# A decoder trunk on one core: the order of the first four half-blocks of the output projection

## What was changed

The first four halves, (0,0), (0,1), (1,0) and (1,1), are computed side by side in three passes over the merged blocks: all four halves for k = 0 to 5, then all four for k = 6, then all four for k = 7. Block b = 1 of the output goes to `pair[3]` in place of `pair[1]`. The other 12 halves run as before. Waits: before the first pass for 6 merged blocks, before the second for 7, before the third for 8.

```diff
+def pair_of(i, k):
+
+    return 3 if i % 3 == 1 and k == 1 else k % 2
...
                 i = 3 * l + 1
-                for b, a in order_of(i):
+
+                def out_product(b, a, ks):
+                    return product(pe, pair[pair_of(i, b)][:, a, 0:HALF], AT_OUT + b, columns(merged_hi, a),
+                                   columns(merged_lo, a), [(k, k) for k in ks], ks[0] == 0, ks[-1] == KD - 1)
+
+                pe.wait_ge(x_done, 16 * (i + 1))
+                for ks in (range(KD - 2), (KD - 2,), (KD - 1,)):
+                    for b, a in order_of(i)[:4]:
+                        if (b, a) == (0, 0):
+                            pe.wait_ge(merged_done, 8 * l + ks[-1] + 1)
+                        if a == 0:
+                            pe.wait_ge(w_split, l * TILES + AT_OUT + b + 3)
+                        mm = out_product(b, a, ks)
+                        if ks[-1] == KD - 1:
+                            mm.then_inc(proj_ready, 1)
+                for b, a in order_of(i)[4:]:
                     if a == 0:
                         pe.wait_ge(w_split, l * TILES + AT_OUT + b + 3)
-                    pe.wait_ge(x_done, nth(i, b - 2, a) if b >= 2 else 16 * (i + 1))
+                    pe.wait_ge(x_done, nth(i, b - 2, a))
                     for k in range(KD):
-                        if b == 0 and a == 0:
-                            pe.wait_ge(merged_done, 8 * l + k + 1)
-                        mm = product(pe, pair[b % 2][:, a, 0:HALF], AT_OUT + b, columns(merged_hi, a),
-                                     columns(merged_lo, a), [(k, k)], k == 0, k == KD - 1)
+                        mm = out_product(b, a, (k,))
...
-                dve.scalar_tensor_tensor(xk, pair[k % 2][:, a, 0:HALF], scale, xk, ALU.mult, ALU.add).then_inc(x_done, 1)
+                dve.scalar_tensor_tensor(xk, pair[pair_of(i, k)][:, a, 0:HALF], scale, xk, ALU.mult, ALU.add).then_inc(x_done, 1)
```

## The computation

```
x = x + 1/2 * swiglu(rms_norm(x, ffn1_norm), ffn1_w_gu, ffn1_w_down)
h = rms_norm(x, mix_norm)
...                                  # z = h @ w_in; attention, gated DeltaNet, HGRN2 -> branches
mg = sigmoid(m_g.reshape(B, T, 3, D_MODEL))
merged = sum(mg[:, :, i] * (branches[i] @ wb[offs[i]:offs[i + 1]]) for i in range(3))
x = x + merged @ w_out
x = x + 1/2 * swiglu(rms_norm(x, ffn2_norm), ffn2_w_gu, ffn2_w_down)
```

## Where the time went without the edit

| | us |
|---|---|
| median of 3 runs | 3154.96 (3149.23 to 3158.53) |
| the profiled execution's own time | 3162.23 |
| its span in the profile | 3160.4 |
| TensorE busy | 2978.3 (94%) |
| VectorE, ScalarE, GpSimd busy | 1130.3, 1116.3, 1129.7 |
| mean granted TensorE clock | 0.963 |

### One profiled run, no edit

How to read it: one execution, slowest core, us unless ns; L and a number is a source line. 1 busy time by engine, 2 the same in 40 slices (tenths; PEclk the granted TensorE clock), 3 DMA queues, 4 the chain that set the end, 5 groups by cost and what they waited for, 6 DMA issues and landing times.

```text
span 3160.4 us, 68819 instructions
## 1 busy us (share of the span) xinstructions
PE 2978.3 (94%) x28868; PEld 2520.7 (80%) x28868; DVE 1130.3 (36%) x2372; ACT 1116.3 (35%) x1951; POOL 1129.7 (36%) x663
## 2 busy tenths in 40 slices
PE   7999999987889999999999999899878899999998
PEld 6888877657778887888888887775677788888887
DVE  4222332744364335222232224236343733452210
ACT  4333332452224233333243323324513332343332
POOL 3344431433122443344434444214231223434344
PEclk9999997998899999999999999979988999999999
DMA  4333340100122232323333333311001222323333
GB/s 161 124 131 101 96 144 23 54 21 15 54 101 88 94 123 79 102 93 99 107 116 116 135 96 121 103 36 47 28 2 66 96 101 90 123 86 96 103 95 120
DMA packets 83997, 283.36 MB, mean 90 GB/s; under 512 B 13378, under 2 KB 22466, under 8 KB 81346
## 3 DMA queue, kind: packets, MB, share of 16 engines
q1 hardware_dynamic: 82066, 273.21, 26.7%
q10 hardware_dynamic: 1712, 6.94, 0.6%
HBM read 265.01 MB, written 15.09 MB: 89 GB/s over the span
## 4 chain that ended last, share of the span: by engine, by line
issue 55%; POOL 22%; PE 17%; DVE 3%; ACT 1%; POOLq 1%; DMA 0%; DVEq 0%; ACTq 0%; SPq 0%
POOL w_lo L2193 21%; PE pair L2244 5%; PE pair L409 2%; PE pair L420 1%; PE pair L446 1%; PE pair L299 1%; PE pair L2217 1%; PE pair L395 1%; PE pair L1069 1%; PE pair L355 1%; DVE arena L1396 1%; PE pair L1071 1%; DVE arena L1493 0%; PE pair L1059 0%; PE pair L331 0%
## 5 line engine op out<-in xcount | busy, mean ns | idle before, releaser
L2193 POOL TENSOR_TENSOR w_lo<-raw,w_hi 128x1024 f16<-128x1024 f32 x451 | 992.7, 2212 | 1751.0 <-ACT w_hi L2189 1733.8
L2217 PE MATMUL pair<-h_hi,w_hi 128*128 128x260 f16 x4192 | 1150.5, 274 | 3.3 <-ACT mixed L484 1.9
L2217 PE MATMUL pair<-h_hi,w_lo 128*128 128x260 f16 x4192 | 1149.8, 274 | 0.0
L2217 PE MATMUL pair<-h_lo,w_hi 128*128 128x260 f16 x4192 | 1149.8, 274 | 0.0
L2217 PE MATMUL pair<-arena,w_hi 128*128 128x260 f16 x4096 | 688.7, 275 | 8.4 <-DVE arena L2817 8.4
L2189 ACT ACTIVATE w_hi<-raw 128x1024 f16<-128x1024 f32 x452 | 463.8, 1051 | 338.1 <-PE pair L2217 207.8
L2217 PE MATMUL pair<-arena,w_lo 128*128 128x260 f16 x2048 | 563.0, 275 | 0.0
L2217 PEld LDWEIGHTS pair<-h_hi,w_hi 128*128 128x128 f16 x4192 | 410.7, 98 | 83.5 <-issue 27.0
L2217 PEld LDWEIGHTS pair<-h_hi,w_lo 128*128 128x128 f16 x4192 | 410.4, 98 | 55.5
L2217 PEld LDWEIGHTS pair<-h_lo,w_hi 128*128 128x128 f16 x4192 | 410.6, 98 | 54.3
L2217 PEld LDWEIGHTS pair<-arena,w_hi 128*128 128x128 f16 x4096 | 401.7, 98 | 64.0 <-DVE arena L2817 9.5
(11 more groups left out here) (444 smaller groups left out, 3200.2 us busy)
## 6 DMA issues: line engine op xcount, KB each, us to landing
raw<-in_w_up SPq DMA_DIRECT2D x180, 512.0 KB, 3.5
raw<-in_w_z SPq DMA_DIRECT2D x84, 512.0 KB, 3.5
raw<-in_w_dn SPq DMA_DIRECT2D x64, 512.0 KB, 3.6
raw<-in_w_mg SPq DMA_DIRECT2D x48, 512.0 KB, 3.7
raw<-in_w_dn SPq DMA_DIRECT2D x32, 384.0 KB, 3.1
raw<-in_w_wb SPq DMA_DIRECT2D x24, 512.0 KB, 3.5
raw<-in_w_out SPq DMA_DIRECT2D x16, 512.0 KB, 3.4
arena<-in_slc_pages SPq DMA_DIRECT2D x32, 128.0 KB, 3.2
```

The lines of the kernel that those rows point to most:

```text
L2193: e.tensor_tensor(w_lo[s % 4], raw[s % 2], w_hi[s % 4], ALU.subtract).then_inc(w_split, 1)
L2217: mm = pe.matmul(out, w[s % 4][:, kw, :], xx(kx), start=(first and i == 0 and p == 0), stop=(last and i == len(ks) - 1 and p == 2))
```

## Timing with the edit

Run time stayed within half a per cent, down by 0.42%.

The changed kernel takes 3139.84 us (median of 11 runs, 3134.15 to 3148.17) against 3154.96 us before (median of 11 too, 3149.23 to 3158.53). The ratio is 0.9958, 95% interval 0.9947 to 0.9968: a saving of 13.3 us (0.0042 x 3155), between 10.1 and 16.7 us.

What follows compares the result with a forecast made beforehand. TensorE was taken to bound the kernel. Waits of 8.4 us plus 4.6 us of clock gave 13.0 us, less 0.8 us for a new wait: 12.2 us saved, 3143 us, range 3136 to 3150.

Steps and rivals of the forecast that it cites:

- The cover: Projection's first pass: 72 matmuls, 7.8 us, would end near 1186.4, after block 7 is there at 1185.4.
- The idle time, 8.4 us: TensorE's four waits for late merged blocks, two per layer, would all go, saving 8.4 us.
- The clock, 4.6 us: With no idle time at the seam, TensorE's clock should not fall behind it, saving about 4.6 us in all.
- The new wait, 0.8 us: Half (2,0) would wait for VectorE to add (0,0) to x: 0.4 us per layer, a cost.
- VectorE catches up with the burst: After four halves finish within 1 us, later halves take TensorE 2.6 us each, VectorE's work about 1.3 us.
- The saving is kept: The norm and feed-forward behind the projection depend on TensorE's end, so the 12.2 us should be kept.
- the strongest rival: TensorE waits through the burst, 5.2 us a layer, and the clock falls again: 3157 us; chance of slower 0.04.

## Looking back

### Why the prediction was right

**The main cause.** TensorE had stood idle twice per layer while the last two of the eight merged blocks were split (8.4 us in four waits), and then ran for some us at the lower of its two clock levels. The change gives it 72 matmuls that need only the first six blocks, so both go. In the trace, from the merge's last product to the first matmul of the next feed-forward, the two layers took 101.3 us before and 88.9 us after, 12.4 us less. With the same order of matmuls but a first wait for all eight blocks, the kernel took 3159.67 us: the gain was gone, with 13.5 us of idle time and a granted clock of 0.50 behind it.

- *The cover.* The prediction said that the first pass of 72 matmuls would end 1.0 us after the last block was ready. It ended 1.2 us after (1181.8 against 1180.6), and no wait for a merged block was left. Right.
- *The idle time, 8.4 us.* Right: these waits left the list. With only two halves side by side 3.8 us stayed, where 4.4 us had been expected for 36 matmuls of cover, and the kernel took 3144.39 us.
- *The clock, 4.6 us.* Right in kind and size. The kernel before with extra matmuls in its waits, so that only the clock could gain, was 4.3 us shorter in the stage, at a granted clock of 1.00 behind the waits where it had been 0.60. Its median fell by 10.1 us, with an interval down to 4.4 us; that surplus lies outside the stage, where the granted clock was higher too (0.968 over the whole kernel, 0.965 before), and its cause is open. The idle time, the clock as measured by this kernel and the new wait make 8.4 + 4.3 - 0.7 = 12.0 us of the stage's 12.4 us.
- *The new wait, 0.8 us.* The prediction put a wait of 0.4 us per layer at the first half that reuses a bank, since VectorE's first addition comes 1.2 us after the first half ends and the other three halves cover 1.0 us. Those two figures give 0.2 us, and no working stands for the 0.4 us. It measured 0.33 us per layer, 0.7 us in all: the wait was foreseen, but that its size came out close is in part luck.
- *VectorE catches up with the burst.* This step was mis-sized. About 1.3 us per half was forecast for addition, square and sum; while GpSimd split a weight tile one of the sums took 1.94 us, and the third addition started 4.4 us after the first, 2.2 us per half. That is still less than TensorE's 2.65 us. TensorE waited for none of these later additions (the closest was done 1.0 us ahead of its need), so the step held in its effect, and the strongest rival, TensorE waiting through the whole burst (3157 us), did not come about.
- *The saving is kept.* Right: behind the stages nothing took it back; the stretch after the second stage is 366.6 us long before and after.

The forecast sum was 12.2 us and 3143 us; the stage gave 12.4 us, and the medians 15.1 us with an interval of 10.1 to 16.7 us. The stage's 12.4 us lie within that interval. What the medians show beyond the stage comes from stretches that the change does not touch (in the two traces 4.8 us before the first stage), and no cause for it is shown. One figure was a little off without harm: 0.108 us per matmul came from 74 matmuls in 8 us, but that count takes in two that reach over the stretch's edges. 72 start in it, which is 0.111 us each, as the starts of groups of three show after (1174.10 and 1174.43).

That the gain comes from the other bank pair was ruled out: with the banks changed alone the kernel took 3153.73 us, ratio 1.0.

### What to carry to other kernels

Where the last operand blocks of a product come late, run several output blocks side by side over the blocks that are there; how many is a sum (time to the last operand over the matmul time per output block), limited by free PSUM banks, with one more look at what the outputs' simultaneous end does to the engine that frees the banks. A short stall on TensorE can cost more than its length: read the granted clock and the number of matmuls in the stretches behind it. Measure such a change between two landmarks around the stage as well as by medians, as whole executions here scattered by as much as the change was worth.

### What the runs showed of the hardware

**A short stall had a price after it, and a shorter one had none.** After waits of 2.18 and 2.03 us, with three matmuls between them, the granted clock fell for some us in both layers of the kernel before. After 0.19 and 1.70 us, with six matmuls between them, it did not fall. The idle time alone does not decide it: in the feed-forward behind the stage, where TensorE was busy for 3.43 and 3.44 us of 5 us, the granted clock of the next 5 us was 0.66 in the kernel with two halves side by side and 1.00 in the changed kernel. After one wait of 6.75 us, 23 matmuls took 4.80 us at 0.50, which is the lower level, 1.2 GHz, of 2.4. The starts of groups of three lie 0.333 us apart at full clock (1174.10, 1174.43 in the timeline after) and 0.65 us at half (1176.80, 1177.45 in the kernel that waits for all): 0.111 and 0.217 us per matmul of 260 columns. The Trainium skill, TensorE: Matmul & The Clock Gate, section Back-to-back issue gap, gives for the isolated gap N / 2.4 + 2.5 ns at the full level and N / 1.2 at the lower, which makes 110.8 and 216.7 ns for N = 260; these traces agree with both, each matmul here having its own weight load.

**Useless work can pay.** 80 extra matmuls put where TensorE would have waited made the stage 4.3 us shorter, by the clock alone: the granted clock behind them was 1.00 where it had been 0.60.

**The late operand's own work was slow beside a neighbour's.** The last two low splits on VectorE took 4.07 us together in the changed kernel's trace (1176.53 to 1180.60), while GpSimd split two weight tiles from 1175.10 to 1180.04. Of the 16 low splits of `merged`, which took 0.69 to 2.62 us each, one of the shortest (at 1168.89) ran while GpSimd was idle. A sum of squares took 0.43 us at 1185.24 with GpSimd idle, and 1.94 us at 1186.71, beside a weight split from 1186.23 to 1188.36. The Trainium skill, GPSIMD Engine Reference, section Specifications, says that GpSimd's interfaces to SBUF are shared with VectorE, with contention where a VectorE instruction has two SBUF inputs, as these subtractions have. The traces agree in that the long ones lie beside GpSimd's work; no run took GpSimd's work away from there, so the cause of the 4.07 us is argued, not shown. Nor is it the whole delay: block 6 is split only after block 7 is summed, and VectorE waited another 1.02 us for ScalarE ahead of the two splits.
